# S5 branch: scratch tensors and tiles with lags, steps and channel tiles innermost

### Which function is being tuned?

```python
ys, s_re, s_im = _s5(uc, s5_re, s5_im, ...)   # y = Re(C x) + D u, x[t] = A x[t-1] + B u[t]
z = gelu(ys)
yc = z * sigmoid(z @ c_glu_w + c_glu_b)
```

### What does the change do?

In `u_scratch`, `k_scratch`, `z_scratch` and the tiles `uc`, `kp`, `drive`, `toep` and `zc` the channel tile moves inside of the step or the lag, so that one DMA descriptor covers a run of 640 bytes (`drive`, `zc`) or 2 KB (`toep`) where it covered 160 or 512 bytes. For TensorE, `drive` is read in runs of 40 elements as before; `toep[:, q % 8, :, q // 8]` is a stationary operand whose columns have a step of 4 elements. The columns of `y` inside a PSUM bank change their order. VectorE writes `kp` with a step of 4 elements.

```diff
         zr = sb("zr", [P, 2, NST // 2, NP])
-        kp = sb("kp", [P, KB, LC, HG], where=at[0] - 2048)
+        kp = sb("kp", [P, LC, HG, KB], where=at[0] - 2048)
         decay = sb("decay", [P, NST // 2, NP])
         rt = sb("rt", [P, 6, 3, NEXP])
...
         pl = sb("pl", [P, NPL])
-        drive = sb("drive", [P, 2 * NST, NCH], where=pl_at)
+        drive = sb("drive", [P, 8, KB, NCH], where=pl_at)
         bs_row = sb("bs_row", [P, DB])
         raw = [sb(f"raw{i}", [P, CHUNK]) for i in range(RAW)]
...
         e_at = at[0]
-        toep = sb("toep", [P, 2 * NST, P])
+        toep = sb("toep", [P, 8, P, KB])
         b_t = sb("b_t", [P, 2, NST, P], where=e_at)
         at[0] = e_at + 22528
...
         ln_rows = sb("ln_rows", [P, 2, DB], where=mix_at + 4 * 3840)
-        uc = sb("uc", [P, KB, LC, NCH], where=mix_at)
+        uc = sb("uc", [P, LC, KB, NCH], where=mix_at)
         zy = sb("zy", [P, KB, 8 * NCH], where=mix_at)
         squares = [sb("squares0", [P, KD, T], where=mix_at), sb("squares1", [P, KD, T], where=mix_at + 4 * 12 * T)]
...
         cpow_dram = nc.dram_tensor("cpow_scratch", [2, P, 2, NST // 2, (LC + 1) * HG], F32).ap()
-        u_dram = nc.dram_tensor("u_scratch", [DEPTH, 8, HG, KB, LC, NCH], F32).ap()
-        k_dram = nc.dram_tensor("k_scratch", [DEPTH, 8, HG, KB, (2 * LC - 1) * HG], F32).ap()
-        z_dram = nc.dram_tensor("z_scratch", [DEPTH, 2, LC, HG, KB, 4, NCH], F32).ap()
+        u_dram = nc.dram_tensor("u_scratch", [DEPTH, 8, HG, LC, KB, NCH], F32).ap()
+        k_dram = nc.dram_tensor("k_scratch", [DEPTH, 8, HG, 2 * LC - 1, KB * HG], F32).ap()
+        z_dram = nc.dram_tensor("z_scratch", [DEPTH, 2, LC, HG, 4, KB, NCH], F32).ap()
         a_bank, v_bank, y_bank = bank[0:3], bank[3:5], bank[7]
...
         v_tok = mix[:, 5120:6656].rearrange("p (b c) -> p b c", b=3)
-        zc = tiles(mix[:, :], 5120)
+        zc = mix[:, 5120:6400].rearrange("p (t k c) -> p t k c", t=LC, k=KB)
         lru_i = tiles(mix[:, :], 6656)
         lru_a, lru_d = tiles(accf, 0), tiles(accf, KB * T)
...
+        def group(t, q):
+
+            return t[:, q % 8, q // 8]
+
+        def y_cols(i):
+
+            at_ = NCH * (2 * (i % 4) + i // 4)
+            return slice(at_, at_ + NCH)
+
         def items(engine, r, item):
             base = 0 if isinstance(r, int) else NEXP * r
...
-            gap = (LC - 1) * HG
-            none = cpow[:, 0, :, :].rearrange("p s n -> p (s n)")[:, 0:KB * gap].rearrange("p (k n) -> p k n", k=KB)
+            none = cpow[:, 0, :, :].rearrange("p s n -> p (s n)")[:, 0:(LC - 1) * KB * HG]
             chain(pool.memset(none, 0.0))
             for l in range(DEPTH):
-                pool.dma_start(k_dram[l, :, :, :, 0:gap].rearrange("g h k n -> (g h) k n"), none).then_inc(k_cleared, 16)
+                pool.dma_start(k_dram[l, :, :, 0:LC - 1].rearrange("g h j n -> (g h) (j n)"), none).then_inc(k_cleared, 16)
             pool.wait_ge(decays_done, 1)
...
                     pool.wait_ge(k_cleared, 16 * DEPTH)
-                pool.dma_start(k_dram[l, :, :, :, (LC - 1) * HG:].rearrange("g h k n -> (g h) k n"),
-                              kp[:, :, :, :].rearrange("p k j h -> p k (j h)")).then_inc(k_written, 16)
+                pool.dma_start(k_dram[l, :, :, LC - 1:].rearrange("g h j n -> (g h) (j n)"),
+                              kp[:, :, :, :].rearrange("p j h k -> p (j h k)")).then_inc(k_written, 16)
                 pool.wait_ge(u_written, 16 * (l + 1))
                     p0 = HG * (LC - 1 - t)
-                    pool.dma_start(drive[p0:p0 + HG].rearrange("p (k g) c -> p k g c", k=KB),
-                                  u_dram[l, :, :, :, t].rearrange("g h k c -> h k g c")).then_inc(u_loaded, 16)
+                    pool.dma_start(drive[p0:p0 + HG].rearrange("p g k c -> p g (k c)"),
+                                  u_dram[l, :, :, t].rearrange("g h k c -> h g (k c)")).then_inc(u_loaded, 16)
                 pool.wait_ge(v_ready, l + 1)
...
                 for t in range(LC):
-                    p0, n0 = HG * (LC - 1 - t), HG * (LC - 1 - t)
-                    pool.dma_start(toep[p0:p0 + HG].rearrange("p (k g) n -> p k g n", k=KB),
-                                  k_dram[l, :, :, :, n0:n0 + P].rearrange("g h k n -> h k g n")).then_inc(toep_loaded, 16)
+                    p0, j0 = HG * (LC - 1 - t), LC - 1 - t
+                    pool.dma_start(toep[p0:p0 + HG].rearrange("p g n k -> p g (n k)"),
+                                  k_dram[l, :, :, j0:j0 + LC].rearrange("g h j n -> h g (j n)")).then_inc(toep_loaded, 16)
                 pool.wait_ge(z_ready, KB * (l + 1))
                 for i in range(4):
-                    pool.dma_start(z_dram[l, i % 2, :, :, 2 * (i // 2):2 * (i // 2) + 2].rearrange("t h k j c -> (t h) (k j c)"),
-                                  zy[:, i]).then_inc(z_written, 16)
+                    pool.dma_start(z_dram[l, i % 2, :, :, :, 2 * (i // 2):2 * (i // 2) + 2].rearrange("t h j k c -> (t h) j (k c)"),
+                                  zy[:, i].rearrange("p (j n) -> p j n", j=4)).then_inc(z_written, 16)
                 pool.wait_ge(z_written, 64 * (l + 1))
                 for g in range(8):
-                    pool.dma_start(zc[HG * g:HG * g + HG].rearrange("p k (t c) -> p k t c", t=LC),
-                                  z_dram[l, g % 2, :, :, :, g // 2].rearrange("t h k c -> h k t c")).then_inc(z_loaded, 16)
+                    pool.dma_start(zc[HG * g:HG * g + HG].rearrange("p t k c -> p t (k c)"),
+                                  z_dram[l, g % 2, :, :, g // 2].rearrange("t h k c -> h t (k c)")).then_inc(z_loaded, 16)
                 pool.wait_ge(states_ready, 2 * (l + 1))
                 pool.wait_ge(lru_ready, l + 1)
...
                         phases(m)
-                    act.activation(uc[:, m], evac(("uc", l, m), P, T).rearrange("p (c s) -> p s c", s=LC), ACT.Copy)\
+                    act.activation(uc[:, :, m], evac(("uc", l, m), P, T).rearrange("p (c s) -> p s c", s=LC), ACT.Copy)\
                         .then_inc(a_free, 1)
                 act.wait_ge(a_free, A.of[("uc", l, KB - 1)][1] + 1)
-                act.dma_start(u_dram[l].rearrange("g h k s c -> (g h) (k s c)"), uc[:, :, :, :].rearrange("p k s c -> p (k s c)"))\
+                act.dma_start(u_dram[l].rearrange("g h s k c -> (g h) (s k c)"), uc[:, :, :, :].rearrange("p s k c -> p (s k c)"))\
                     .then_inc(u_written, 16)
                     split(l, 7 + 2 * j)
...
                     for k in range(KB):
-                        dve.scalar_tensor_tensor(kp[:, k, 0], eye[:, :], sm("c_d", l, k), src[:, k, 0], ALU.mult, ALU.add)\
+                        dve.scalar_tensor_tensor(kp[:, 0, :, k], eye[:, :], sm("c_d", l, k), src[:, k, 0], ALU.mult, ALU.add)\
                             .then_inc(dve_done, 1)
                         n[0] += 1
-                    chain(dve.tensor_copy(kp[:, :, 1:], src[:, :, 1:]))
+                    chain(dve.tensor_copy(kp[:, 1:].rearrange("p j h k -> p k j h"), src[:, :, 1:]))
                     dve.sem_inc(k_ready, 1)
                 def states(i, ahead):
...
                     for m in range(KB):
-                        turned = [t.rearrange("p (t c) -> p t c", t=LC) for t in (glu_t[:, m], zc[:, m])]
+                        turned = [glu_t[:, m].rearrange("p (t c) -> p t c", t=LC), zc[:, :, m]]
                         dve.scalar_tensor_tensor(yc[:, m].rearrange("p (c t) -> p t c", t=LC), turned[0], 1.0, turned[1],
...
                                 mm = pe.matmul(s5_bank[64 * g:64 * g + 64, c, NCH * s:NCH * s + NCH],
-                                               b_t[:, c, half_ * i + s, 64 * g:64 * g + 64], drive[:, 2 * (half_ * i + s) + g],
+                                               b_t[:, c, half_ * i + s, 64 * g:64 * g + 64], group(drive, 2 * (half_ * i + s) + g),
                                                start=True, stop=True)
...
                             q = 2 * (s0 + i) + g
-                            pe.matmul(y_banks[ct + g][:, NCH * i:NCH * i + NCH], toep[:, q], drive[:, q], start=i == 0, stop=False)
+                            pe.matmul(y_banks[ct + g][:, y_cols(i)], toep[:, q % 8, :, q // 8], group(drive, q), start=i == 0, stop=False)
                         return
                             rows_ = slice(64 * g, 64 * g + 64)
-                            mm = pe.matmul(y_banks[ct + g][:, NCH * i:NCH * i + NCH], cpow[rows_, c, s0 + i, HG:],
+                            mm = pe.matmul(y_banks[ct + g][:, y_cols(i)], cpow[rows_, c, s0 + i, HG:],
                                            sx[rows_, c, s0 + i], start=False, stop=c == 1 and i == 7)
                                 mm.then_inc(y_full, 1)
...
                             product(a_take(("glu", l, m))[:, 0:T], [w[:, k, c:c + P] for k in range(KB)],
-                                    [zc[:, k] for k in range(KB)], a_full)
```

(1 more changed line is left out.)

### Where does the old version spend its time?

One profiled execution on the slowest core, in us unless ns is written; L12 is line 12 of the kernel. 1 busy time (PEld: TensorE's weight loads), 2 busy tenths in 40 slices (PEclk: granted clock), 3 DMA queues, 4 the chain that ended last, 5 costly groups with the idle time before them and its releaser, 6 DMA issues.

```text
span 1356.4 us, 22526 instructions
## 1 busy us (share of the span) xinstructions
PE 1271.2 (94%) x8926; PEld 1235.1 (91%) x8926; DVE 962.9 (71%) x1208; ACT 684.3 (50%) x788; POOL 95.0 (7%) x163
## 2 busy tenths in 40 slices
PE   4979799999899999989989999989999999999995
PEld 3968799899899999979879989989999999999995
DVE  6998834466677667656682445658988888888886
ACT  4556223345443244346722334477667667666763
POOL 5202102000200000010210200000000000000000
PEclk8989899999999999989989999979999999999998
DMA  6333744345655456274374534548887987887981
GB/s 230 113 109 93 144 149 142 106 159 170 204 181 192 155 178 212 90 255 155 96 155 141 147 106 151 188 151 337 322 323 291 334 327 280 336 338 269 336 330 45
DMA packets 49418, 272.74 MB, mean 201 GB/s; under 512 B 6208, under 2 KB 6784, under 8 KB 36272
## 3 DMA queue, kind: packets, MB, share of 16 engines
q1 hardware_dynamic: 42048, 243.55, 50.9%
q0 software_dynamic: 6704, 25.33, 7.6%
q10 hardware_dynamic: 576, 2.62, 0.5%
HBM read 260.87 MB, written 10.60 MB: 200 GB/s over the span
## 4 chain that ended last, share of the span: by engine, by line
PE 69%; DVE 18%; issue 7%; ACT 5%; DMA 1%; POOL 0%; DVEq 0%; ACTq 0%; POOLq 0%
PE bank L2034 21%; PE bank L2036 20%; PE bank L2035 20%; DVE w_lo L1236 3%; DVE mw_lo L1242 2%; ACT mw_hi L875 2%; PE bank L2293 1%; PE bank L2025 1%; ACT w_hi L868 1%; DVE x L1928 1%; PE bank L2162 1%; PE s_bank L2162 1%; DMA small<-small_in 0%; DVE rs L1257 0%; PE s_bank L2104 0%
## 5 line engine op out<-in xcount | busy, mean ns | idle before, releaser
L1242 DVE TENSOR_TENSOR mw_lo<-mraw,mw_hi 128x2816 fp32r<-128x2816 f32 x96 | 295.9, 3089 | 41.2 <-ACT mw_hi L875 40.8
L875 ACT ACTIVATE mw_hi<-mraw 128x2816 fp32r<-128x2816 f32 x96 | 245.2, 2554 | 17.7 <-PE bank L2036 17.7
L2034 PE MATMUL bank<-hn_hi,w_hi 128*128 128x320 f32 x656 | 214.2, 327 | 27.0 <-DVE w_lo L1236 14.7
L1236 DVE TENSOR_TENSOR w_lo<-raw,w_hi 128x1024 fp32r<-128x1024 f32 x128 | 154.8, 1225 | 74.0 <-ACT w_hi L868 72.3
L2035 PE MATMUL bank<-hn_lo,w_hi 128*128 128x320 f32 x656 | 206.4, 315 | 0.0
L2036 PE MATMUL bank<-hn_hi,w_lo 128*128 128x320 f32 x656 | 206.2, 314 | 0.0
L2034 PE MATMUL bank<-mw_hi,x_hi 128*128 128x352 f32 x512 | 168.2, 329 | 4.6 <-DVE x_lo L1869 3.1
L2036 PE MATMUL bank<-mw_hi,x_lo 128*128 128x352 f32 x512 | 165.5, 323 | 0.0
L2035 PE MATMUL bank<-mw_lo,x_hi 128*128 128x352 f32 x512 | 164.8, 322 | 0.0
L868 ACT ACTIVATE w_hi<-raw 128x1024 fp32r<-128x1024 f32 x128 | 132.6, 1051 | 60.9 <-PE bank L2036 48.0
L2034 PEld LDWEIGHTS bank<-hn_hi,w_hi 128*128 128x128 f32 x656 | 126.4, 193 | 34.0 <-DVE w_lo L1236 17.7
(11 more groups left out here) (466 smaller groups left out, 2798.7 us busy)
## 6 DMA issues: line engine op xcount, KB each, us to landing
mraw<-w_moe_in SPq DMA_DIRECT2D x96, 1408.0 KB, 7.7
raw<-w_in_in SPq DMA_DIRECT2D x88, 512.0 KB, 4.1
uraw<-w_gu_in SPq DMA_DIRECT2D x44, 512.0 KB, 3.7
raw<-w_br_in SPq DMA_DIRECT2D x24, 512.0 KB, 3.8
uraw<-w_dn_in SPq DMA_DIRECT2D x16, 704.0 KB, 4.2
raw<-w_wo_in SPq DMA_DIRECT2D x16, 512.0 KB, 3.7
toep<-k_scratch POOLq DMA_DIRECT2D x16, 256.0 KB, 10.6
pl<-pl_in POOLq DMA_DIRECT2D x2, 1840.0 KB, 8.3
```

What stands on the lines that cost most here:

```text
L875: act.activation(mw_hi[c % MSPLIT][:, :], mraw[slot][:, :], ACT.Copy).then_inc(hi_ready, 1)
L1236: dve.tensor_tensor(w_lo[g % SPLIT][:, :], raw[slot][:, :], w_hi[g % SPLIT][:, :].bitcast(F32), ALU.subtract).then_inc(lo_ready, 1)
L1242: dve.tensor_tensor(mw_lo[c % MSPLIT][:, :], mraw[c % MRAW][:, :], mw_hi[c % MSPLIT][:, :].bitcast(F32), ALU.subtract).then_inc(lo_ready, 1)
L2034: pe.matmul(out, w_h[k], x_h[k], start=start and k == 0, stop=False)
```

### How long did it take before?

| | |
|---|---|
| median of 3 runs | 1361.65 us |
| the profiled execution, time / span | 1358.44 us / 1356.4 us |
| TensorE matmul busy | 1271.2 us (94%) |
| VectorE busy | 962.9 us (71%) |
| ScalarE busy | 684.3 us (50%) |
| DMA packets | 49418, of them under 512 B 6208 |
| GpSimd's DMA queue (q0) | 6704 packets, 25.33 MB, 7.6% of 16 engines' span |
| chain that ended last | PE 69%, DVE 18%, issue 7%, ACT 5%, DMA 1% |
| toep loads, 256 KB each, x16 | 10.6 us from issue to landing (median) |
| drive loads, 80 KB each, x16 | 5.6 us |
| z loads, 80 KB each, x16 | 4.0 us |

### What did the forecast say?

The prediction took TensorE, busy for 94% of the span, to bound the kernel. From 1361.65 us it took 0.93 for the drive wait and added 0.47 for the kp copy and 7.8 for toep loads: 1369.0 us, range 1360.2 to 1373.5.

### What happened to the run time?

Run time went up by 2.8%.

| | before | after |
|---|---|---|
| median of 3 runs | 1361.65 us | 1403.13 us (1393.36 to 1405.32) |
| ratio | | 1.0284, 95% interval [1.0208, 1.0359] |
| span of the profiled execution | 1356.4 us | 1401.0 us |
| mean granted TensorE clock | 0.973 | 0.945 |

The change made the kernel 41.5 us slower by the medians; the ratio goes by the means of the runs (1400.6 and 1362.0 us) and stands for 38.6 us. The first view is the page of the kernel after: busy times, instruction count, TensorE's granted clock in 40 slices, and the DMA packets.

What follows compares the result with a forecast made beforehand.

Steps and rivals of the forecast that it cites:

- the stepped load slows as VectorE's stepped write does: TensorE's loads of stationary toep columns with a 16-byte step: 61 ns more for each of 128, 7.8 us, all on the path.
- the ratio that was borrowed: VectorE's result with a 32-byte step against a plain one of 128x320, 823 against 490 ns, 1.68 times, applied to toep loads.
- the 90 ns from one record to the next: Four toep records between 176.22 and 176.58, taken as paced by their weight loads, 90 ns each.
- The way out that was named: At the toep loads, TensorE reads 16-byte steps at full pace; only VectorE terms are left, 1361.2 us; no separate chance given.
- The sum: Whole kernel: 1361.65 - 0.93 + 0.47 + 7.8 = 1369.0 us.
- at most 0.93 us of the 4.5 us wait for the drive tiles reaches the end: TensorE's two drive waits go, but its next wait, for w_lo, follows VectorE's chain, which idled only 0.93 us in layer 0.
- the copy into `kp` grows by 0.47 us: VectorE's strided kp copy grows by 0.47 us, at 1.04 ns an element, taking back half of the 0.93 in layer 0.
- fewer and larger pieces of `toep` and `z` are worth nothing: Loads of toep and z hold up no engine on the path, so their smaller piece count gains nothing.

### Why was the prediction right in direction and wrong in size?

The cause of the loss is the 16-byte step between the columns of `toep`, which TensorE loads as stationary operand. With that step alone brought into the kernel before, it went from 1358.97 to 1393.35 us; with the lag-kernel side (`kp`, `k_scratch`, `toep`) alone put back, the changed kernel took 1357.87 us. The step acts twice: each load takes 329 ns in place of 190, and TensorE's clock then falls to half in most of the output stages. The prediction had the first at half its size and left the second out.

- *That the stepped load slows as VectorE's stepped write does, 1.68 times, 61 ns for each of 128 records, 7.8 us.* The mechanism was right, the term too small. The load's own record did grow by nearly the ratio that was borrowed, 190 to 329 ns, 1.73 times; that it came so close is luck, as nothing in the trace before tied the two engines together. But the ratio was put on the 90 ns from one record to the next. Loads overlap in the trace (190 ns long, their products 90 ns apart), and that distance grew 2.25 times: four records take 0.81 to 0.82 us in place of 0.36 to 0.37, so 113 ns more each, and 128 of them make an estimate of 14.5 us. With the loads set more thinly and the clock whole, the measured price was 12.9 us. The way out that was named, that TensorE reads such steps at full pace, did not hold.
- *What it left out: the clock.* The sum priced everything at 2.4 GHz, as the trace of before shows the output stages (1.00). In the changed kernel's profiled execution three of four output stages ran most of their length at 0.50. Three projection products and eight records of plain small products took 2.10 us there (187.91 to 190.01) against 1.20 us at full clock (788.96 to 790.16). The step that failed is the sum itself, in which the loads' own time was the only added price on TensorE; some 26.5 us of the loss appeared only where the slow loads stood densely and the clock fell. From the first slow load of each of these stages to the fall TensorE showed no idle time; it spent 0.82 of every 1.34 us on four slow small products, where before it was 0.36 of 0.88 us. The run with the same slow loads one product at a time, 0.35 of every 0.88 us, begun one projection earlier, kept the clock and took 1371.25 us.
- The lengths of the output stages fit this. From its first `toep` product to its last `cpow` product a stage took 15.97 us before. With the slow loads it took 19.61 us where the clock held, 3.64 us more, or 14.6 us for four. In the changed kernel the three that fell took 27.32, 28.05 and 27.75 us, together 24.3 us above 19.61, and the clock stayed at half for another 4 to 6 us behind each, which cost some 7 us in all (an estimate, half of that time). That makes 46 us, against the 44.6 us by which the span grew.
- What decides which stage falls stays open. The same slow loads in the same dense order kept the clock at 1.00 in one stage of the changed kernel and in three of the four with the stepped read alone. A changing number of falls would explain the wide scatter of both (1393.36 to 1405.32 us with a mean clock of 0.954 to 0.945; 1383.76 to 1408.24 us with 0.964 to 0.941), where the kernel before scatters by 1.5 us; only one execution of each was profiled.
- *That at most 0.93 us of the 4.5 us wait for the drive tiles reaches the end.* Borne out, as far as the interval goes. With the lag-kernel side put back that wait vanished, VectorE's idle time before the states too, and the waits for `w_lo` grew from 19.2 to 23.8 us. The kernel gained 0.0006 of its time, 0.8 us, with an interval from 2.2 us faster to 0.4 us slower.
- *That the copy into `kp` grows by 0.47 us.* It grew from 0.62 to 0.97 us, by 0.35 us.
- *That fewer and larger pieces of `toep` and `z` are worth nothing.* Nothing speaks against it: no engine on the path waited for them before, `toep` even took 12.3 us from issue to landing in place of 10.6, and all of the new layout but the lag-kernel side is worth some 0.8 us, by its interval at most 2.2.

The Trainium skill (SBUF — State Buffer, Specifications (TRN2)) says that SBUF is read in lines of 16 bytes, that two accesses to a line are needed for full bandwidth, and that each crossing to a new line costs. The runs agree: with a step of 8 bytes, two columns to a line, a load took 196 ns against 190 plain; with 16 bytes, a line for each column, 329 ns. They show the price of the steps; the lines themselves no run shows.

### What carries over to other kernels?

A layout that pleases the DMA must also be read by an engine: before moving an index innermost, look at what step it leaves in TensorE's stationary operand. Here an 8-byte step between fp32 columns cost 6 ns a load and a 16-byte step 139 ns, so keep the step at 8 bytes at most, or leave that tile alone if nothing waits for its DMA. When a ratio is borrowed for a slower load, ask whether it belongs on the load's record or on the distance between overlapping loads. A slow load in a full stretch of TensorE is not priced by its own time alone: here the granted clock fell with it for most of three stages out of four, so look at the clock of that stretch, and consider setting the slow pieces further apart. And when a DMA wait is taken away, look for the next wait behind it: here 4.5 us of waiting came back as 4.6 us behind VectorE.

### What was not expected of the hardware?

- TensorE's clock fell to half although its records show no idle time: the windows of the changed kernel have it busy for all of 4.00 us before, during and after the fall (176 to 188). In each 4 us they hold 21 or 22 matmul records, where the kernel before has 34 to 38. The clock stayed low through plain loads, for 24 to 27 us.
- At half clock a group of four slow `toep` records takes no longer from start to start than at full clock: 0.74 us (183.38 to 184.12 in the changed kernel) against 0.82 us. Their price does not follow the engine's clock.
- The profile's packet counts did not fall with the larger pieces: 6209 packets under 512 bytes after, 6208 before. The count does not go by such pieces: the sixteen `toep` loads of 256 KB would alone have been 8192 pieces of 512 bytes, and GpSimd's queue counted 6704 packets in all. GpSimd's issue of a `drive` load did become shorter, 532 ns in place of 814 (medians), and a `drive` load landed after 4.7 us in place of 5.6.
